# Modulation tiles moved to a later stage, two squares of each norm summed on TensorE, and one fused norm at the border of two towers

**Profiler page.** The page is one execution under the profiler, slowest core; times in us unless marked ns, Lnnn a source line. Parts: engine busy times, 40 slices in busy tenths (PEclk is TensorE's granted clock), DMA queues, the critical chain, the costliest instruction groups (busy, mean ns, idle before and its releaser), DMA issues.

```text
span 3105.4 us, 37291 instructions
## 1 busy us (share of the span) xinstructions
PE 2812.7 (91%) x13456; PEld 2203.7 (71%) x13456; DVE 1779.0 (57%) x2535; ACT 1093.5 (35%) x1659; POOL 1157.0 (37%) x545
## 2 busy tenths in 40 slices
PE   1989987999999899889999798788999989799997
PEld 0755566888888655568888577456888869678886
DVE  8839767634546518679999853874432440543143
ACT  4225533221312325532333431563433432344242
POOL 5279312323233268035444231002444434234443
PEclk9999998999999999999999898899999999899999
DMA  6410023323223220035555331101222322122322
GB/s 256 137 67 1 1 92 126 138 93 122 101 102 122 82 101 1 1 116 190 192 192 186 119 136 53 45 33 55 88 95 96 99 83 95 55 81 95 95 96 73
DMA packets 82262, 303.56 MB, mean 98 GB/s; under 512 B 8929, under 2 KB 10465, under 8 KB 81249
## 3 DMA queue, kind: packets, MB, share of 16 engines
q1 hardware_dynamic: 81856, 298.42, 27.9%
q10 hardware_dynamic: 288, 3.55, 0.3%
HBM read 299.83 MB, written 2.10 MB: 97 GB/s over the span
## 4 chain that ended last, share of the span: by engine, by line
PE 78%; DVE 12%; issue 4%; ACT 3%; DMA 1%; POOL 1%; SPq 0%; DVEq 0%; ACTq 0%; POOLq 0%
PE psum L1472 26%; PE psum L1647 15%; PE psum L1186 10%; PE psum L1668 8%; PE psum L1206 3%; PE psum L1224 3%; PE psum L1288 3%; PE psum L1262 2%; PE psum L1557 2%; DVE product_scratch L1811 1%; PE psum L1274 1%; DVE tiny L2207 1%; DVE rstd L1754 1%; PE psum L1380 1%; PE psum L1361 1%
## 5 line engine op out<-in xcount | busy, mean ns | idle before, releaser
L556 POOL TENSOR_TENSOR w_lo<-w_raw,w_hi 128x1024 fp32r<-128x1024 f32 x346 | 873.4, 2525 | 1894.8 <-ACT w_hi L630 1894.8
L630 ACT ACTIVATE w_hi<-w_raw 128x1024 fp32r<-128x1024 f32 x346 | 367.4, 1062 | 1323.8 <-PE psum L1472 564.1
L1816 DVE CUSTOM_DVE_ANT_0 mod_w<-mod_w,conditions 128x1024 f32<-128x1024 f32 x176 | 315.0, 1790 | 5.2
L1791 DVE SCALAR_TENSOR_TENSOR residual<-psum,modulation,residual 128x512 f32<-128x512 f32 (+1 forms) x168 | 111.7, 684 | 323.8 <-PE psum L1668 157.1
L1647 PE MATMUL psum<-in_hi,w_hi 128*128 128x512 f32 x672 | 261.6, 389 | 2.0 <-DVE small_w L2301 1.0
L1647 PE MATMUL psum<-in_lo,w_hi 128*128 128x512 f32 x672 | 261.4, 389 | 0.0
L1647 PE MATMUL psum<-in_hi,w_lo 128*128 128x512 f32 x672 | 261.4, 389 | 0.0
L1186 PE MATMUL psum<-in_hi,w_hi 128*128 128x512 f32 (+1 forms) x688 | 230.2, 375 | 4.8 <-ACT mixer_space L697 2.6
L1472 PE MATMUL psum<-hidden_hi,w_hi 128*128 128x512 f32 (+1 forms) x768 | 230.1, 354 | 1.0 <-DVE hidden_lo L2085 0.7
L1472 PE MATMUL psum<-hidden_lo,w_hi 128*128 128x512 f32 (+1 forms) x768 | 229.6, 353 | 0.0
L1472 PE MATMUL psum<-hidden_hi,w_lo 128*128 128x512 f32 (+1 forms) x768 | 229.6, 353 | 0.0
(11 more groups left out here) (253 smaller groups left out, 5576.5 us busy)
## 6 DMA issues: line engine op xcount, KB each, us to landing
w_raw<-stream_dram SPq DMA_DIRECT2D x346, 512.0 KB, 3.8
mod_w<-mods_dram SPq DMA_DIRECT2D x176, 512.0 KB, 3.5
mixer_space<-mods_dram SPq DMA_DIRECT2D x12, 512.0 KB, 10.9
small_w<-small_w_dram SPq DMA_DIRECT2D x2, 2048.0 KB, 11.1
in_hi_space<-dft_x_dram SPq DMA_DIRECT2D x2, 2048.0 KB, 8.8
residual<-tokens_dram ACTq DMA_DIRECT2D x1, 3072.0 KB, 13.4
conditions<-conditions_dram SPq DMA_DIRECT2D x2, 1024.0 KB, 5.9
in_lo_space<-mods_dram SPq DMA_DIRECT2D x4, 512.0 KB, 12.4
```

What stands on the lines that cost most here:

```text
L556: nc.gpsimd.tensor_tensor(wlo[:, (j % 2) * 1024:(j % 2 + 1) * 1024], raw3[:, j, :], whi[:, (j % 2) * 1024:(j % 2 + 1) * 1024].bitcast(F32) ...
L630: nc.scalar.activation(whi[:, (j % 2) * 1024:(j % 2 + 1) * 1024], raw3[:, j, :], ACT.Copy).then_inc(hi_ready, 1)
L1791: last = nc.vector.scalar_tensor_tensor(res3[:, m, s0:s1], bank(2 * (t % 2) + b, c1=s1 - s0), M(block_, chunk, m, 1 - b), res3[:, m, s0:s1 ...
L1816: nc.vector.tensor_tensor_reduce(w_tile, w_tile, cvec[:, 0:D], 1.0, 0.0, ALU.mult, ALU.add, dots[:, q:q + 1]).then_inc(mod_done, 1)
```

**Timings so far.**

| | before |
|---|---|
| median of 3 runs | 3120.28 us (3106.13 to 3120.8) |
| profiled execution, its time and span | 3107.19 us, 3105.4 us |
| TensorE busy | 2812.7 us (91%) |
| VectorE busy | 1779.0 us (57%) |
| ScalarE busy | 1093.5 us (35%) |
| GpSimd busy | 1157.0 us (37%) |
| chain that ended last | PE 78%, DVE 12%, issue 4%, ACT 3% |

**Computes.**

```python
# modulation of a block: one vector product of the condition with (1024 x 6144) weights
m_lat = (silu(c) @ ada_w[l] + ada_b[l])            # six chunks: shift, scale, gate; twice
h     = rms_norm(x, g) * (1 + scale) + shift       # at each mixer and each feed-forward

# first tower, block l: x += gate * mixer(h); x += gate * (square(relu(h2 @ w1)) @ w2)
x = rms_norm(x, final_norm_g)                      # border: the first tower's end
# second tower, block 0: attention over context and latents (QKV, heads, output)
#   x += gate * attention(h_lat, h_ctx); x += gate * conv_ffn(h2)
# second tower, block 1: latents alone
#   x += gate * sgu(h); x += gate * conv_ffn(h2);  return rms_norm_2(x, final_norm_2)

def conv_ffn(h, w_up, conv_w, conv_b, w_down):     # three taps along the tokens
    g, u = split(conv3(h @ w_up, conv_w, conv_b))  # hidden width 2816
    return (silu(g) * u) @ w_down
```

**Modification.** Of the last block's 48 modulation tiles, 24 leave the first tower's second MLP (16 tiles a quarter become 10) and 24 leave QKV and attention; all 48 are done in the first feed-forward stage: four in each turn of four up tiles, and four in the last down part. In each norm VectorE's sum ends with square 5, and TensorE adds squares 6 and 7 by products of their own. At the border the second tower's norm is taken from the unscaled residual, with the gains of both norms multiplied and the two inverse roots multiplied; the latents' eight blocks come first and the context's eight behind them, and the first tower's output itself is written later, among the QKV tiles. The last split of a stage goes behind its squares on ScalarE.

```diff
-MOD_QUARTER = [CH // QUARTERS, 16]
-MOD_QK = MOD_ATT = 12
+MOD_QUARTER = [CH // QUARTERS, 10]
+MOD_TURN, MOD_DOWN = 4, 4
...
 # SyncE, loads of the first feed-forward stage
+            for part, kk in enumerate(FFN_PARTS):
+                with sp.Fori(0, kk // 2) as i:
+                    for j in range(4):
+                        w_step(i * 4 + (n + j), (n + j) % 4)
+                        m_step(m0 + j, i * MOD_TURN)
+                n, m0 = n + 2 * kk, m0 + kk // 2 * MOD_TURN
+                for j in range(kk):
+                    w_step(n + j, (n + j) % 4)
+                    if part and j < MOD_DOWN:
+                        m_steps(m0 + j, 1)
...
 # ScalarE, at the end of each stage that a norm follows
                 for j in range(OUT_TILES):
-                    ahead(n0 + IN_TILES + j)
+                    if j < OUT_TILES - 1:
+                        ahead(n0 + IN_TILES + j)
                     if j:
                         squares(v, cols, t0 + IN_TILES + j - 1, j - 1)
                 squares(v, cols, t0 + IN_TILES + 7, 7)
+                ahead(n0 + IN_TILES + OUT_TILES - 1)
...
 # ScalarE, border
-            shifted(ALL, lambda k, which: M(2, 0, k, which))
+            shifted(LAT, lambda k, which: M(2, 0, k, which))
+            shifted(CTX, lambda k, which: M(2, 0, k, which))
...
 # TensorE
             def norm(v, cols):
-                pe.wait_ge(sq_added, 6 * sq(v) + 6)
+                pe.wait_ge(sq_added, 5 * sq(v) + 5)
                 for (s0, s1), dst in sum_banks(cols):
                     pe.matmul(dst, ones[:, :], rstd[:, s0:s1], start=True, stop=False)
-                pe.wait_ge(sq_ready, 8 * sq(v) + 8)
-                for (s0, s1), dst in sum_banks(cols):
-                    mm = pe.matmul(dst, ones[:, :], tmp2[:, 1, s0:s1], start=False, stop=True)
+                for k in (6, 7):
+                    pe.wait_ge(sq_ready, 8 * sq(v) + k + 1)
+                    for (s0, s1), dst in sum_banks(cols):
+                        mm = pe.matmul(dst, ones[:, :], tmp2[:, k % 2, s0:s1], start=False, stop=k == 7)
                 mm.then_inc(sum_ready, 1)
...
             for j in range(1, QK_TILES):
                 name, idx = QK_ORDER[j]
+                if j == 2:
+                    pe.wait_ge(norm_out, 8 * 6)
...
 # VectorE
             def add_square(v, k, cols):
-                if k in (0, KD - 1):
+                if k in (0, KD - 2, KD - 1):
                     return
...
 # VectorE, border
             gain_table(8, "mixn", 0, 2, 1, 2)
+            chain.mark(nc.vector.tensor_tensor(coef[:, 8:16], coef[:, 8:16], V("fin1", 0, KD), ALU.mult))
             dve.wait_ge(rstd_ready, v + 1)
             x = rstd[:, NC_:T]
             nc.vector.tensor_tensor(x, r_final, r_final, ALU.mult).then_inc(final_mean, 1)
             dve.wait_ge(final_mean, 1)
             nc.vector.tensor_tensor(x, bank(4), x, ALU.mult).then_inc(final_mean, 1)
-            final_norm("fin1", r_final)
             v += 1
-            dve.wait_ge(norm_out, 8 * 5)
             n0 = N_BLOCK2
-            norm(v, ALL, ...)
+            dve.wait_ge(rstd_ready, v + 1)
+            chain.mark(nc.vector.tensor_tensor(x, x, r_final, ALU.mult))
+            chain.wait()
+            for seg in (LAT, CTX):
+                norm(v, seg, ...)
...
 # VectorE, QKV
-                if j < MOD_QK:
-                    mod_tile(m0 + j, j, False)
-            mod_out(m0, MOD_QK, group, False)
+                if 3 <= j < 3 + KD:
+                    final_norm(j - 3, "fin1", r_final, final_out)
...
 # VectorE, attention
-                if d < 2 * MOD_ATT and d % 2 == 0:
-                    mod_tile(m0 + d // 2, d // 2, False)
-                if d == 2 * MOD_ATT:
-                    mod_out(m0, MOD_ATT, group, False)
...
 # VectorE, first feed-forward stage, behind each up tile
+                            if m0 is not None:
+                                mod_tile(m0 + j, j, False, shift=i * MOD_TURN)
+                        if m0 is not None:
+                            mod_out(i * MOD_TURN + m0, MOD_TURN, i + group, False)
...
                     for m in range(8):
+                        if m0 is not None and part and 1 <= m <= MOD_DOWN:
+                            mod_tile(m0 + m - 1, m - 1, False)
```

More of the change, by code:

```diff
@@ L220, in both @@
         def both(layer_segs):
-            return [(CTX, 0), (LAT, 1)] if layer_segs == ALL else [(LAT, 1)]
+            return [(CTX, 0), (LAT, 1)] if layer_segs == ALL else [(CTX, 0)] if layer_segs == CTX else [(LAT, 1)]
         def w(t):
@@ L273, in two_towers @@
         final_mean = sem("gained_mean")
+        final_out = sem("first_tower_out")
         sum_ready = sem("norm_sums")
@@ L532, in _ @@
                     sp.dma_start(cvec[:, :], a["conditions"][1]).then_inc(cond_landed, 16)
-            for j in range(QK_TILES + V_TILES):
-                w_step(N_BLOCK2 + j, (N_BLOCK2 + j) % 4)
-                if j < MOD_QK:
[L536 to L539, removed]
+            w_steps(N_BLOCK2, N_FFN[0] - N_BLOCK2)
+            n = N_FFN[0]
+            for part, kk in enumerate(FFN_PARTS):
[8 more added lines that the diff above has]
+                        m_steps(m0 + j, 1)
+                n += kk
             sp.wait_ge(tile_done, N_FFN[0])
@@ L646, in square @@
                 if k >= 3:
-                    act.wait_ge(sq_added, 6 * sq(v) + k - 2)
+                    act.wait_ge(sq_added, 5 * sq(v) + k - 2)
                 dst = rstd[:, cols[0]:cols[1]] if k == 0 else tmp2[:, k % 2, cols[0]:cols[1]]
@@ L914, in quarter @@
                     for j in range(MLP_STEPS):
-                        ahead(n1 + j, i * MLP_STEPS)
+                        if not (last_one and j == MLP_STEPS - 1):
+                            ahead(n1 + j, i * MLP_STEPS)
                         if last_one and j > 8:
@@ L943, in _ @@
                     square_gained(7)
+                ahead(n1 + QUARTERS * MLP_STEPS - 1)
             t2 = 2 * (IN_TILES + OUT_TILES + 64)
@@ L1077, in _ @@
             for j in range(OUT_TILES):
-                ahead(n0 + QK_TILES + V_TILES + j)
+                if j < OUT_TILES - 1:
+                    ahead(n0 + QK_TILES + V_TILES + j)
                 if j:
@@ L1081, in _ @@
             squares(v, LAT, t2 + QK_TILES + V_OUTS + 7, 7)
+            ahead(n0 + QK_TILES + V_TILES + OUT_TILES - 1)
             t3 = t2 + QK_TILES + V_OUTS + OUT_TILES
@@ L1118, in ffn @@
                     for j in range(kk):
-                        ahead(nb + 2 * kk + j)
+                        if not (part and j == kk - 1):
+                            ahead(nb + 2 * kk + j)
                         while part and (m + 1) * kk <= 8 * j:
@@ L1125, in ffn @@
                         m += 1
+                    if part:
+                        ahead(nb + 3 * kk - 1)
                     pair0 += kk
@@ L1162, in _ @@
             for j in range(OUT_TILES):
-                ahead(N_SGU + SGU_U + SGU_V + j)
+                if j < OUT_TILES - 1:
+                    ahead(N_SGU + SGU_U + SGU_V + j)
                 if j:
@@ L1166, in _ @@
             squares(v, LAT, t5 + 7, 7)
+            ahead(N_SGU + SGU_U + SGU_V + OUT_TILES - 1)
             t6 = t5 + OUT_TILES
@@ L1511, in swap_pairs @@
                   .then_inc(s2["perm"], 1)
-            pair(n0, t2, (LAT, LAT), lambda k: pe.wait_ge(norm_out, 8 * 5 + k + 1))
+            pair(n0, t2, (LAT, LAT), lambda k: pe.wait_ge(norm_out, 8 * 4 + k + 1))
             for j in range(1, QK_TILES):
                 name, idx = QK_ORDER[j]
+                if j == 2:
+                    pe.wait_ge(norm_out, 8 * 6)
                 if j >= 2:
@@ L1734, in norm @@
                     if k >= 2:
-                        dve.wait_ge(norm_out, 8 * v + k - 1)
+                        dve.wait_ge(norm_out, 8 * o + k - 1)
                     for (s0, s1), b in segs:
@@ L1751, in add_square @@
                 if k > 1:
-                    dve.wait_ge(sq_added, 6 * sq(v) + k - 1)
+                    dve.wait_ge(sq_added, 5 * sq(v) + k - 1)
                 x = rstd[:, cols[0]:cols[1]]
@@ L1770, in add_gained, with final_norm @@
                 add_beside(k, sq_gain, sq_gain_added, gained_sum, gained[:, k % 2, :])
[L1772 to L1776, removed]
+            def final_norm(k, name, r, done):
+                nc.vector.scalar_tensor_tensor(res3[:, k, NC_:T], res3[:, k, NC_:T], V(name, k), r,
+                                               ALU.mult, ALU.mult).then_inc(done, 1)
             def gain_table(dst, name, i, block_, chunk, w_):
@@ L2143, in _ @@
             nc.vector.tensor_tensor(x, bank(4), x, ALU.mult).then_inc(final_mean, 1)
-            final_norm("fin1", r_final)
             v += 1
-            dve.wait_ge(norm_out, 8 * 5)
             n0 = N_BLOCK2
-            norm(v, ALL, lambda k, which: coef[:, 8 + 8 * which + k:9 + 8 * which + k],
-                 lambda k, which: M(2, 0, k, which))
```

(36 more changed lines are left out.)

**Estimate beforehand.** The prediction took TensorE to bound the kernel, at 91% of the span. Its terms, 32 + 4 + 8 - 2 = 42 us off 3120.28, gave 3078 us, range 3056 to 3102.

**Effect.** The edit saved 1.0% of the run time.

| | before | after |
|---|---|---|
| median | 3115.26 us (4 runs, 3106.13 to 3120.8) | 3080.62 us (4 runs, 3075.79 to 3087.24) |
| ratio of after to before | | 0.9895, 95% interval 0.9873 to 0.9917 |
| profiled execution, span | 3105.4 us | 3085.5 us |
| TensorE busy | 2812.7 us | 2821.5 us |
| VectorE busy | 1779.0 us | 1728.5 us |

The account below looks back on a forecast made before the run.

Parts of the forecast that it names:

- The three gains: Time saved at the norms (32 us), at the border between the towers (4 us) and in attention (8 us).
- the one cost: 48 modulation tiles moved into the first feed-forward stage: nearly all hidden, plus 2 us for late drains and loop starts.
- The norms, 4 us each for eight, 32 us: Eight norms after the launch: TensorE's wait for the sum of squares falls from 5 to 1.5 us; first product slips in.
- The border, 4 us: Between towers: final-norm operations leave the chain, TensorE's pair starts earlier, but the third tile's wait loses much; 4 us saved.
- Attention, 8 us: Twelve modulation tiles leave attention, where the chain runs through VectorE; one took 1.13 us, some were covered: 8 us saved.
- The feed-forward, plus 2 us: First feed-forward stage: 48 added tiles, 62 us of VectorE, nearly all hidden; late drains and loop starts cost 2 us.
- The way to the other side: Feed-forward's 44 up tiles: VectorE, stretched by GpSimd's splits, releases banks 1.5 us late each, 66 us, giving about 3144 us.

**Why the prediction was right, and where it was off.**

The forecast was 42 us less, 3078 us; measured were 34.6 us between the medians, 33 by the ratio, and 3080.62 us. The three gains were forecast at 44 us and are 41.7 by the profiles, although two of their parts were off; the one cost was forecast at 2 us and is 8.7. That the time itself came out within 3 us is partly luck: the 3120.28 us that it was taken from are 5 us above the later median of 3115.26.

**The main cause.** Call the time from TensorE's last product ahead of a norm to its first product of the next stage a gap. The eight gaps behind the launch shrank from 110.5 to 69.9 us, 40.6 us; the first feed-forward stage gave 8.7 back, and the rest is small. In the kernel before, the sum over the partitions had to wait for VectorE's add of square 6. At the norm behind attention TensorE waited 4.25 us for it. The add started 1.70 us behind TensorE's last product, since ScalarE did the split of the stage's last weights before square 6, and it took 2.49 us, since GpSimd's part of that split was under way. With the split alone moved behind the squares it started after 0.70 us and took 0.68, and TensorE waited 1.44 us. The four products of the sum then took 1.98 us instead of 3.45, at a granted clock of 1.00 instead of 0.56, so the gap fell by 4.28 us, from 11.66 to 7.38.

Two parts of the change cure this wait. With the sums on TensorE alone the kernel took 3088.32 us against 3115.61 (ratio 0.9922), with the split moved alone 3093.58 against 3115.88 (0.9929). The gaps fell by 21.3 and by 21.0 us. With both parts and the border's, the modulation left in its old places, they fell from 110.5 to 77.7, 32.9 us, of which the border alone accounts for 3.8; so the two together bring about 29 and not 42: they overlap.

The add and the split read two operands each from SBUF. The Trainium skill, page "SBUF — State Buffer", section "Who interferes with whom", says that a VectorE instruction with two SBUF inputs and a GpSimd instruction that reads SBUF exclude each other, and that the one which comes later blocks for the whole of the other. This case agrees: the add ended at 2161.81 us, 0.54 us behind the split's end at 2161.27, and took 0.68 us where no split was under way.

**The norms, 4 us each for eight, 32 us: right for seven of them.** The seven gaps apart from the border's fell by 27.70 us, 4.0 each on the average (0.8 to 6.1); the waits in them fell from 33.2 to 6.4 us. At the border the sums on TensorE alone brought only 1.2 us (24.32 to 23.14), as VectorE was behind with modulation tiles there. The prediction gave ScalarE, kept free, as the reason for moving the split, and that was 1.0 of the 2.8 us of wait that this move saved at the norm behind attention; the other 1.8, GpSimd's hold on the add, it did not name. It reached the right size because it started from the measured waits, in which both were. That the sum's first product would slip into the wait is seen too: it now starts with the end of the last tile. At the norm behind attention:

```profile
2144.14 1.02 PE L1259 MATMUL psum<-rstd,ones 128*128 128x512 f32 x2
2144.99 1.94 PE L1263 MATMUL psum<-scratch,ones 128*128 128x512 f32 x4
```

**The border, 4 us: right in the mechanism, and in size as far as it can be told.** The border changed alone gave a ratio of 0.9989, 3.4 us, with an interval of 0.9973 to 1.0005. In its profile the pair started 5.0 us earlier after TensorE's last product, and the stage behind gave 2.4 back, as the prediction said, since the third tile waits for the context's norm and the split behind it.

**Attention, 8 us: too much.** In the kernel after the change with only the modulation tiles back in their old places, QKV and attention took 398.4 us instead of 394.6: 3.8 us. The step that failed is the price times the count: twelve tiles of 1.13 us on the chain were taken as mostly paid there, and 3.8 of their 13.6 us were. What the prediction left out is the other side of the same move: with 24 tiles out of the second MLP, VectorE is no longer behind at its end, and the border gap is 11.41 us instead of 18.62. That these 7.2 us make up for it is luck.

**The feed-forward, plus 2 us: the largest miss.** It cost 8.7 us, 363.2 to 371.9. The prediction priced the 48 tiles and found them hidden; they are, for with one bias add per part in the place of one per turn (and VectorE's turns unrolled) the stage took 363.3 us and the kernel 3071.0 against 3115.88. It did not price the 4-column bias add behind each turn. VectorE and GpSimd in such a turn of the kernel after the change:

```profile
2183.18 1.22 DVE L1836 CUSTOM_DVE_ANT_0 mod_w<-mod_w,conditions 128x1024 f32<-128x1024 f32 x1
...
2184.59 2.07 DVE L1847 TENSOR_TENSOR modulation<-modulation_dots,vectors 128x4 f32 x1 [0.19 <-DVE modulation_dots L1836]
2187.21 0.75 DVE L2313 SCALAR_TENSOR_TENSOR small_w<-psum,vectors,small_w 128x511 f32<-128x511 f32 x1 [0.54 <-DVE modulation L1847]
2188.11 0.75 DVE L2318 SCALAR_TENSOR_TENSOR small_w<-psum,vectors,small_w 128x511 f32<-128x511 f32 x1 [0.15 <-DVE small_w L2313]
...
2183.98 2.67 POOL L563 TENSOR_TENSOR w_lo<-w_raw,w_hi 128x1024 fp32r<-128x1024 f32 x1 [2.95 <-ACT w_hi L637]
```

The add starts at 2184.59, inside GpSimd's split (2183.98 to 2186.65), and ends with it at 2186.66; over the whole run its median is 167 ns. The next bank is released 2.20 us later, behind the loop's step and two reads of the bank, at 2188.86, and TensorE starts the turn at 2188.91, 22.72 us after the last one instead of 21.77: nine late turns of 0.95 us are 8.6 us. The loop's own step went with the add when the turns were unrolled, and its share was not measured by itself: 0.54 us lie between the add and the next read here, and 0.23 where the add stood inside the turn. It is the collision of the norm again, in a place where there had been none.

**The way to the other side,** 1.5 us at each of 44 up tiles, had the right mechanism (modulation work held up by GpSimd's splits releases banks late) and the wrong size: one tile in each turn was late, nine of 44, by 0.95 us.

**What to carry to other kernels.**

When an operation with two SBUF operands stands in the chain of VectorE while GpSimd splits weights, price it by the split's length, not by its own: here 0.68 became 2.49 us and 0.17 became 2.07. A small operation of that kind belongs once per stage and not in each turn of a loop, and a stage's last split belongs behind the work that a norm waits for. Such a collision costs only what stands behind it. The change has a third one, at the border: the multiplication of the two norms' gains, 128 by 8 elements, took 2.20 us beside the split that had been moved there, and 0.17 us with the modulation tiles in their old places, where it ran later.

```profile
1741.59 2.20 DVE L2159 TENSOR_TENSOR coefficients<-coefficients,vectors 128x8 f32<-128x8 f32 x1
...
1742.84 0.63 ACT L966 ACTIVATE small_w<-small_w 128x512 f32<-128x512 f32 x1
...
1743.72 0.68 DVE L2162 TENSOR_TENSOR rstd<-small_w 128x512 f32<-128x512 f32 x1
```

VectorE's next operation needs the inverse root that ScalarE ended at 1743.47, and it started at 1743.72, so at most 0.3 of the 2.0 us were lost.

When work is moved to an engine that has room, price every operation that comes along and what the next bank's release waits for, not only the sum of the load.

**What the runs showed of the hardware that was not expected.**

The wait at a norm also cost clock. The granted clock of TensorE in the kernel before, in the wait behind the last tile and in the two sums that followed; then that of the kernel after in its sums, which take up at once:

```profile
2157.60:2161.80 4.20, 0.02 (x1) 0.00 (x0) 3.23 (x2) 2.10 (x3) 2.34 (x1) 1.00 0.24 97
2161.80:2165.40 3.60, 3.44 (x4) 0.96 (x4) 0.02 (x1) 0.05 (x1) 0.00 (x0) 0.56 0.50 146
```

```profile
2144.10:2147.00 2.90, 2.83 (x7) 0.87 (x6) 0.75 (x1) 1.60 (x3) 0.15 (x1) 1.00 0.45 161
```

After 4.20 us without products it was 0.56 of full speed, near the level of 1.2 GHz, and the first sum took 1.73 us; with no wait it stayed at 1.00 (2.4 GHz), and the same sum took 1.02. After a wait of 1.44 us, with the split moved alone, the clock was 1.00 too, and the sum took 1.12. The length of the wait does not settle it: after two other waits of 4.18 us the same sum took 1.13 us at one norm and 2.08 at another.

The first MLP has two speeds at the same granted clock of 1.00. The same 480 us of it, 520 to 1000, in the kernel before and after:

```profile
520.00:1000.00 480.00, 480.00 (x2771) 423.21 (x2771) 251.01 (x340) 113.81 (x155) 153.75 (x58) 1.00 0.32 112
```

```profile
520.00:1000.00 480.00, 480.00 (x2718) 416.19 (x2718) 246.34 (x335) 112.51 (x154) 150.89 (x58) 1.00 0.32 112
```

TensorE is busy throughout, yet one does 2771 products and the other 2718, 2% fewer, which makes 10 us over the stage. Of the eight kernels profiled, four fell on either side. The four runs of the kernel with one bias add per part lie as far apart: 3065.32 us twice, 3076.67 and 3076.84. The profile is of the slowest and has the slower MLP; that the others differ by the same cause is not shown. What decides it stays open. It is a third of the whole gain, and with the 5 us of the stage behind it, it is why the two spans differ by 20 us where the medians differ by 35.
